# A hybrid decoder layer on 8 cores: four turns moved from TensorE to DMA, narrow matmul groups paired, a second state buffer and another order of the first loads

## The chip, the cores and the metric

The kernel runs on the 8 cores of one Trainium2 chip. Each core takes one of the 8 prompts and 16 of the 128 sample sequences; the cores don't exchange data. The metric is the device time in microseconds of the slowest core.

## The reference

One layer with two branches over x (prompt: 2048 tokens of 1024 channels per core; sample: 16 sequences of 4 tokens, so 64 rows).

```python
h = rmsnorm(x, g_pre)
q, k, v, z_a, r, glu_in, z_b, g_a, g_b = split(h @ w_in)
log_a = log_sigmoid(r @ w_a_up + b_a_up) / 16          # per token and key channel
S_t = exp(log_a_t) * S_{t-1} + k_t^T v_t ;  o_t = q_t S_t      # 4 heads, 128 x 256
y_a = (rmsnorm(o) * silu(z_a)) @ w_a_out
u = glu_a * sigmoid(glu_g);  c = causal depthwise conv (31 taps) of u
y_b = (silu(layernorm(c)) * silu(z_b)) @ w_b_out
x = x + (sigmoid(g_a) * y_a + sigmoid(g_b) * y_b) @ w_o
x = x + sigmoid(x @ w_pg) * (p @ w_pe)
y = rmsnorm(x)
```

The outputs are y for prompt and sample, the final states S and the last 30 rows of u.

## The kernel before

All products are in bf16 with sums in fp32. A core works through its tokens in two halves of 1024 tokens (`hf` 0 and 1); the 64 sample rows ride with half 0, as a ninth chunk of tokens (j = 8) of width 64. Each engine has its own instruction order written out by hand (`pe_program`, `act_program`, `dve_program`, `pool_program`, `sp_program`); semaphores (`Sig`, with `up` and `ge`) tie them together. Outputs of matmuls go to seven PSUM banks that are handed out in turn (`Banks.take`, which makes TensorE wait until the oldest bank has been read out); the eighth, `PT`, is for transposes alone.

The stages of a half, in TensorE's order, are: V (tokens on the partitions, `tm`), with r and the gate's up-projection z between; K and Q per head (channels on the partitions, `fm`); z_a; then eight chunks j of 128 tokens, each with scores (`att`), state update (`dS`), the first half of glu, the output o, the second half of glu and the convolution of channel block j - 2; then the gates g_b, the LayerNorm sums (`mean`, `msq`), z_b, y_b, g_a and y_a; then the output product with `w_o` per chunk of tokens ("wo"), and last the embedding gate ("pg", "pe") per chunk.

Weights come as slabs of 1 MB (bf16 in SBUF, read as fp32 and cast on the way) on the POOL queue, five slab buffers deep. x, the convolution's input through DRAM (`u_d`, `e_d`, `rep`), the states and the outputs go over the SP queue. TensorE transposes of 8 blocks of 128x128 (`rows_tr`, `kd_tr`) make

- h^T of both halves (`h_tr`): half 0 in the first phase, one turn per chunk; half 1 between the products g_a and y_a of half 0 (`H_GA`, `H_WA`);
- the decayed k with tokens on the partitions (`kd_tr`, one per head and half, copied from PT by ScalarE, `kd_copy`);
- the normalized o with channels on the partitions (`on_tr`, one per chunk, read out of PT by VectorE in `og`);
- x1^T, the input of the gate w_pg (`x1_tr`, one per chunk, copied by VectorE).

In the first phase chunk j of half 0 goes load, square sum on ScalarE (`h_stats`), the root on POOL (`h_rstd`), scaling on VectorE (`h_comp`), turn on TensorE, copy on VectorE, V product. ScalarE does `h_stats(j + 2)` ahead of `vcopy(j)`. The scale row g_pre is loaded already spread over 128 partitions (512 KB).

The final states of the 16 sample sequences are made in half 1, strewn between other work: `sample_dS(q)` on TensorE, `s_out(q)` on VectorE, which takes the old state in `S0f` and writes `Sout`, then on SP the store of `Sout` and the load of the next state into `S0f`:

```python
sp.wait_ge(*v_so.ge(q))
sp.dma_start(out=gss[q], in_=Sout[:]).then_inc(*e_gss.up(q))
if q < 15:
    sp.dma_start(out=S0f[:], in_=sgla[q + 1]).then_inc(*e_s0f.up(q + 1))
```

The state's share of the sample outputs (`sample_q(q)`, four matmuls with 64 stationary columns, one per head) runs in half 0, one q after each channel block of z_b and y_b.

Of the kernel before, what the change touches and what calls it, by code (L numbers as in the profile page):

```python
# [11 lines left out]
D = 1024  # L12
# [18 lines left out]

H_GA, H_WA = {3: 0, 5: 3, 7: 4}, {1: 1, 3: 2, 4: 5, 6: 6, 7: 7}
# [41 lines left out]
def build_program(known):  # L74
# [105 lines left out]

    rCV = [rT0 + 38528, rHA]
# [49 lines left out]
    e_cst, e_vec, e_gpre, e_cstb, e_wr, e_wup, e_wpe, e_sct, e_ext, e_zero = [dsig("d_" + n) for n in ("cst", "vec", "gpre", "cstb", "wr", "wup", "wpe", "sct", "ext", "zero")]  # L231
# [7 lines left out]
    e_s0f, e_gss = dsig("d_s0f"), dsig("d_gss")  # L239
# [4 lines left out]
    g_ga, g_ya, g_gb, g_yb, g_wo, g_x1, g_pg, g_pe, g_so, g_sdS = [sig("mm_" + n) for n in ("ga", "ya", "gb", "yb", "wo", "x1", "pg", "pe", "so", "sdS")]  # L244
# [4 lines left out]
    a_x1, a_pg, a_ss, a_hT, a_rl, a_rs = [sig("a_" + n) for n in ("x1", "pg", "ss", "hT", "rl", "rs")]  # L249
# [4 lines left out]
    v_wo, v_x1, v_sg, v_y, v_x2 = [sig("v_" + n) for n in ("wo", "x1", "sg", "y", "x2")]  # L254
# [15 lines left out]
    H = (0, 1)  # L270

# [14 lines left out]
    def pe_program(pe):  # L286
# [20 lines left out]

        pt_free = []
# [13 lines left out]
        def h_tr(hf, j):  # L322
            pe.wait_ge(*v_h.ge(hf, j))
            rows_tr(hrow(hf, j), 8, TS(j), g_h, (hf, j), v_hT if hf == 0 else a_hT, hf, j)
# [23 lines left out]
        def kd_tr(hf, hd):  # L348
            pe.wait_ge(*v_kdT.ge(hf, hd, len(BL[hf]) - 1))
            pt_take()  # L350
            for j in range(8):
                ins = pe.transpose(out=PT[:, j, :], in_=kdT[hd % 2][:, j * 128:(j + 1) * 128], identity=ident_b)
            ins.then_inc(*g_kdT.up(hf, hd))
            pt_free.append((a_kdec, hf, hd))

# [16 lines left out]
        def sample_q(q):  # L372

            pe.wait_ge(*e_s0b[q % 8].ge(q))
            for hd in range(4):
                ins = pe.matmul(so[hd // 2][64 * (hd % 2):64 * (hd % 2) + 64, 0:256], lhsT=qpad[:, hd, q * 64:q * 64 + 64],  # L376
                                rhs=S0b[q % 8][:, hd * 256:(hd + 1) * 256], start=False, stop=(q == 15))
            ins.then_inc(*g_so.up(q))
# [12 lines left out]
        pe.wait_ge(*e_cstb.ge())  # L391
        h_tr(0, 0)
        for hf in H:
# [7 lines left out]
            if hf == 0:  # L401
# [20 lines left out]
            else:  # L422
                pe.wait_ge(*a_hT.ge(1, 7))
# [9 lines left out]
            for hd in range(4):  # L433
# [4 lines left out]
                if hd:  # L438
                    kd_tr(hf, hd - 1)
                if hf:  # L440
                    sample_dS(S_KQ[hd])
            for c in range(8):
# [4 lines left out]
                if c == 0:  # L447
                    kd_tr(hf, 3)
# [1018 lines left out]
```

## Time and profile before

| | us |
|---|---|
| median of 3 runs | 919.88 |
| the profiled execution | 926.24 |
| its span, slowest core (core 1) | 925.1 |
| spans of all cores | 910.8 to 925.1 |
| TensorE busy on that core | 866.9 |
| VectorE / ScalarE / GpSimd busy | 485.8 / 374.3 / 134.6 |

The span is from the first to the last instruction of the core. PE is TensorE's matmul queue and PEld its loads of stationary operands, which overlap it. A busy time joins instructions that overlap, so it is less than count times mean. The granted clock of TensorE was 0.99 to 1.00 on every core.

### The profile page before, as it was taken

Reading aid. Unit: us, or ns where it says so; the run is one execution under the profiler, and the core shown is the slowest. Engines: PE = TensorE matmul, PEld = TensorE weight load, DVE = VectorE, ACT = ScalarE, POOL = GpSimd, SP = SyncE. Lnnn points to the kernel's source line nnn. Section 1 sums busy time; section 2 is a strip of 40 time slices with the busy share of each in tenths; the row PEclk is TensorE's granted clock in tenths of the full one; section 3 lists DMA queues with packets and bytes.
Section 4 is the critical chain, followed back from the end, with each engine's and each line's share of the span. In section 5 each row is a group of like instructions: output and inputs, shape, how many; then the busy total and the mean of one; then the engine's idle time right before and its main releaser. Section 6 shows DMA issues by size and latency. Waiting matters only on the chain.

```text
span 925.1 us, 17261 instructions; the slowest of 8 cores (910.8 to 925.1 us)
## 1 busy us (share of the span) xinstructions
PE 866.9 (94%) x6076; PEld 461.6 (50%) x6076; DVE 485.8 (53%) x846; ACT 374.3 (40%) x732; POOL 134.6 (15%) x201
## 2 busy tenths in 40 slices
PE   1799999999999999999999996999999999899995
PEld 0346666656565556655444442444544444344542
DVE  3469315444348233564596761365553854345468
ACT  2472445545367204432357331454452850210244
POOL 2310001011021102110273000011100000000045
PEclk9999999999999999999999997999999999999998
DMA  8997557887693696946527666688777169763004
GB/s 205 172 157 151 92 83 133 159 157 161 124 137 54 126 195 130 237 86 174 91 115 157 104 160 164 144 186 191 163 182 158 62 179 185 198 113 91 2 23 159
DMA packets 46595, 128.66 MB, mean 139 GB/s; under 512 B 13151, under 2 KB 16496, under 8 KB 40368
## 3 DMA queue, kind: packets, MB, share of 16 engines
q0 software_dynamic: 11552, 57.33, 38.9%
q1 hardware_dynamic: 34960, 70.24, 27.2%
q8 instruction: 51, 0.84, 0.4%
q14 instruction: 32, 0.26, 0.1%
HBM read 161.54 MB, written 25.02 MB: 202 GB/s over the span
## 4 chain that ended last, share of the span: by engine, by line
PE 82%; DMA 9%; DVE 4%; issue 2%; ACT 1%; POOL 1%; SPq 1%; DVEq 0%; ACTq 0%; POOLq 0%
PE ps L295 47%; PE ps L304 19%; PE ps L366 6%; DMA S0f<-sgla 5%; PE pst L318 2%; DMA slab<-wslab 2%; PE ps L621 2%; DVE Sout L917 1%; DMA u_d<-ur 1%; PE ps L535 1%; PE ps L537 1%; PE ps L385 1%; PE ps L476 1%; PE ps L376 1%; DVE za L981 1%
## 5 line engine op out<-in xcount | busy, mean ns | idle before, releaser
L295 PE MATMUL ps<-hA,slab 128*128 128x384 bf16 (+1 forms) x1472 | 242.2, 322 | 3.2 <-ACT sg L749 3.2
L295 PE MATMUL ps<-hB,slab 128*128 128x512 bf16 (+2 forms) x1088 | 231.8, 370 | 14.2 <-DVE Sout L917 14.2
L295 PEld LDWEIGHTS ps<-hA,slab 128*128 128x128 bf16 x1472 | 141.5, 98 | 94.6 <-issue 9.0
L295 PEld LDWEIGHTS ps<-hB,slab 128*128 128x128 bf16 x1088 | 104.7, 98 | 129.7 <-issue 21.9
L1148 POOL DMA_DIRECT2D slab<-wslab x48 | 28.2, 588 | 394.6 <-PE ps L295 318.0
L304 PE MATMUL ps<-slab,mT 128*128 128x512 bf16 (+1 forms) x272 | 61.3, 379 | 3.2 <-DVE mT L1104 3.2
L304 PE MATMUL ps<-slab,x1T 128*128 128x512 bf16 (+1 forms) x272 | 62.2, 379 | 0.0
L917 DVE SCALAR_TENSOR_TENSOR Sout<-S0f,Ebl,ps 128x256 f32<-128x256 f32 x64 | 26.4, 475 | 65.4 <-DMA S0f<-sgla 40.9
L366 PE MATMUL ps<-rep,wc 128*32 128x512 bf16 (+1 forms) x1024 | 58.8, 381 | 1.5 <-ACT on L764 0.9
L295 PE MATMUL ps<-za,slab 128*128 128x512 bf16 (+2 forms) x320 | 58.3, 342 | 0.0
L1152 POOL TENSOR_SCALAR small<-small 128x1 f32<-128x1 f32 (+3 forms) x51 | 24.1, 472 | 231.6 <-ACT on L760 157.8
L823 ACT ACTIVATE gT<-ps 128x352 bf16<-128x352 f32 (+2 forms) x40 | 20.8, 522 | 77.3 <-PE ps L295 72.8
L683 ACT ACTIVATE x1b<-xt 128x1024 bf16<-128x1024 f32 (+1 forms) x17 | 18.0, 1057 | 66.4 <-DVE xt L1116 66.4
L295 PEld LDWEIGHTS ps<-za,slab 128*128 128x128 bf16 x320 | 31.1, 98 | 25.3
L1081 DVE SCALAR_TENSOR_TENSOR mT<-gT,ps 128x352 bf16<-128x352 bf16 (+2 forms) x40 | 23.5, 592 | 37.8 <-PE ps L295 37.8
L981 DVE SCALAR_TENSOR_TENSOR za<-pst,vec,za 128x512 bf16<-128x512 bf16 x32 | 22.5, 746 | 39.1 <-PE pst L318 39.1
L366 PEld LDWEIGHTS ps<-rep,wc 128*32 128x32 bf16 (+1 forms) x1024 | 27.8, 96 | 30.5 <-issue 7.3
L1116 DVE SCALAR_TENSOR_TENSOR xt<-ps,xt 128x512 f32<-128x512 f32 (+1 forms) x34 | 23.5, 691 | 36.0 <-PE ps L304 36.0
L993 DVE TENSOR_TENSOR attm<-ps,cstb 128x512 bf16<-128x512 f32 x16 | 11.0, 687 | 59.8 <-PE ps L471 59.8
L304 PEld LDWEIGHTS ps<-slab,mT 128*128 128x128 bf16 (+1 forms) x272 | 26.0, 98 | 32.5 <-issue 4.3
L304 PEld LDWEIGHTS ps<-slab,x1T 128*128 128x128 bf16 (+1 forms) x272 | 26.5, 99 | 31.4 <-issue 0.8
L1014 DVE SCALAR_TENSOR_TENSOR ur<-sg,ps 128x352 bf16<-128x352 bf16 (+2 forms) x40 | 23.7, 593 | 29.8 <-PE ps L295 28.2
(163 smaller groups left out, 1142.5 us busy)
## 6 DMA issues: line engine op xcount, KB each, us to landing
slab<-wslab POOLq DMA_DIRECT2D x48, 1024.0 KB, 11.5
rep<-u_d SPq DMA_DIRECT2D x48, 257.8 KB, 4.5
xt<-x_p SPq DMA_DIRECT2D x16, 512.0 KB, 8.4
S0f<-sgla SPq DMA_DIRECT2D x16, 512.0 KB, 7.8
gss<-Sout SPq DMA_DIRECT2D x16, 512.0 KB, 6.7
y_p<-xt SPq DMA_DIRECT2D x15, 512.0 KB, 2.7
rep<-u_d SPq DMA_DIRECT2D x16, 257.5 KB, 5.7
xa<-x_p SPq DMA_DIRECT2D x8, 512.0 KB, 15.0
```

The source lines that it names most:

```text
L295: ins = pe.matmul(p[:, 0:n], lhsT=sl[:, k * 512 + off:k * 512 + off + 128], rhs=src[:, k, c0:c0 + n], start=(k == 0), stop=(k == 7))
L304: ins = pe.matmul(p[0:TS(j), 0:512], lhsT=src[:, k, col(j)], rhs=sl[:, k * 512:(k + 1) * 512], start=(k == 0), stop=(k == 7))
L318: ins = pe.transpose(out=PT[:, k, 0:rows], in_=src[0:rows, k * 128:(k + 1) * 128], identity=ident_b[0:rows, 0:rows])
L366: ins = pe.matmul(p[32 * i:32 * i + 32, 0:n], lhsT=w[0:rows, i * 8 + q, :], rhs=src, start=(q == 0), stop=(q == 7))
L823: A(out=gT[:, c, c0:c0 + n], in_=ps.of("ga", hf, c, b)[:, 0:n], func=AF.Tanh, scale=0.5).then_inc(*a_ga.up(hf, c, b))
L917: ins = STT(out=Sout[:, hd * 256:(hd + 1) * 256], in0=S0f[:, hd * 256:(hd + 1) * 256], scalar=Ebl[:, hd, 8 + q:9 + q], in1=ps.of("sdS", q, ...
L981: ins = STT(out=za[:, c::2, col(j)], in0=PT[:, c::2, :], scalar=ggla[:, c:c + 1], in1=za[:, c::2, col(j)], op0=ALU.mult, op1=ALU.mult)
L1014: STT(out=ur[j % 2][:, c0:c0 + n], in0=sg[k % 2][:, 0:n], scalar=1.0, in1=p[:, 0:n], op0=ALU.add, op1=ALU.mult).then_inc(*v_u.up(hf, j, b))
L1081: STT(out=mT[:, c, c0:c0 + n], in0=gT[:, c, c0:c0 + n], scalar=1.0, in1=ps.of("yb", hf, c, b)[:, 0:n], op0=ALU.add, op1=ALU.mult).then_inc ...
L1116: STT(out=xt[j][0:TS(j), h * 512:(h + 1) * 512], in0=ps.of("wo", hf, h, j)[0:TS(j), :], scalar=0.5, in1=xt[j][0:TS(j), h * 512:(h + 1) * 512],
L1148: pool.dma_start(out=slabs[g % NB][:], in_=wslab[n]).then_inc(*e_slab[g % NB].up(hf, SLABS[n]))
L1152: pool.tensor_scalar(out=dst, in0=src, scalar1=n * EPS, scalar2=None, op0=ALU.add).then_inc(*s_v.up(*event))
```

## The change

- **First loads.** The slab V0 goes onto the POOL queue ahead of everything else. The small constants (identity, masks, `wr`, `wup`) come over the SP queue as fp32 and are cast by VectorE. g_pre and g_final come as one row each; four matmuls with a stationary row of ones spread them over the partitions, and VectorE scales them out of PSUM. ScalarE runs `h_stats` three chunks ahead, and writes its squares into `Sb[1]` in place of the h buffer.
- **Turns by DMA.** h^T of half 1, the decayed k, o and x1^T are each turned by one DMA (`transpose=True`) from ScalarE's queue, SBUF to SBUF, 128 x 1024 bf16 for a full chunk. The turn of o goes into one buffer, `onT`, which `og` reads; the turn waits for `og` of the chunk before. x1's turn uses the two buffers `x1b`.
- **Two state buffers.** `S0f` becomes a pair. The second one lies over `wpe`, which is therefore loaded and scaled a second time in half 1. SP loads state q + 2 after `s_out(q)`.
- **Narrow groups.** `mean` and `msq` use 64 stationary columns each, and are put in the two halves of one bank; the sample chunk's two products of wo, pg and pe are put together in the same way (`both`); `sample_q` uses 32 columns per head, in four quarters of a bank, and runs four q in a row. The pair of LayerNorm sums makes ScalarE write mean and root twice, for the lower and the upper partitions.
- `sample_dS` in the chunk loop moves ahead of the second half of glu.

```diff
-                if hd:
-                    kd_tr(hf, hd - 1)
...
-            def on_tr(j):
-                pe.wait_ge(*a_on.ge(hf, j, 3))
-                rows_tr(on[j % 2], 8, 128, g_on, (hf, j), v_og, hf, j)
+            def o_done(j):
                 ps.give(("o", hf, j, 0), a_on, hf, j, 3)
                 ps.give(("o", hf, j, 1), a_on, hf, j, 3)
...
+        def both(g, sig_, a, b, src, n, freed, *fevent):
+            p = ps.take(pe, g, 0, 0, 8)
+            for k in range(n):
+                for h, sl in ((0, a), (1, b)):
+                    ins = pe.matmul(p[64 * h:64 * h + 64, 0:512], lhsT=src[:, k, 1024:1088], rhs=sl(k), start=(k == 0), stop=(k == n - 1))
...
                 for c in range(8):
-                    pe.matmul(pm[:, 0:n], lhsT=ones_b, rhs=cv[:, c, c0:c0 + n], start=(c == 0), stop=(c == 7))
-                for c in range(8):
-                    ins = pe.matmul(pq[:, 0:n], lhsT=ones_b, rhs=sq[:, c, c0:c0 + n], start=(c == 0), stop=(c == 7))
+                    pe.matmul(p[0:64, 0:n], lhsT=ones_b[:, 0:64], rhs=cv[:, c, c0:c0 + n], start=(c == 0), stop=(c == 7))
+                    ins = pe.matmul(p[64:128, 0:n], lhsT=ones_b[:, 0:64], rhs=sq[:, c, c0:c0 + n], start=(c == 0), stop=(c == 7))
...
+        def kd_turn(hf, hd):
+            act.wait_ge(*v_kdT.ge(hf, hd, len(BL[hf]) - 1))
...
+            act.dma_start(out=kdec[:, :, hd * 128:(hd + 1) * 128], in_=KDT[hf][hd % 2][:], transpose=True).then_inc(*e_kd[hd % 2].up(hf, hd))
...
+        def h_turn(hf, j):
+            act.wait_ge(*v_h.ge(hf, j))
+            act.dma_start(out=hB[:, :, col(j)], in_=hrow(hf, j)[:], transpose=True).then_inc(*e_hT[j % 2].up(j))
...
         def x1_copy(hf, j):
             act.wait_ge(*v_wo.ge(hf, 1, j))
             if j >= 2:
-                act.wait_ge(*g_x1.ge(hf, j - 2))
+                act.wait_ge(*e_x1T[j % 2].ge(hf, j - 2))
             A(out=x1b[j % 2][0:TS(j), :], in_=xt[j][0:TS(j), :], func=AF.Copy).then_inc(*a_x1.up(hf, j))
+            act.wait_ge(*a_x1.ge(hf, j))
+            act.dma_start(out=x1T[:, :, col(j)], in_=x1b[j % 2][0:TS(j), :], transpose=True).then_inc(*e_x1T[j % 2].up(hf, j))
...
+                act.wait_ge(*(v_og.ge(hf, j - 1) if j else g_dS.ge(hf, 1)))
+                act.wait_ge(*a_on.ge(hf, j, 3))
+                act.dma_start(out=onT[:], in_=on[j % 2][:], transpose=True).then_inc(*e_on.up(hf, j))
...
                 if hd >= 2:
-                    dve.wait_ge(*g_kdT.ge(hf, hd - 2))
+                    dve.wait_ge(*e_kd[hd % 2].ge(hf, hd - 2))
...
-            if q < 15:
-                sp.dma_start(out=S0f[:], in_=sgla[q + 1]).then_inc(*e_s0f.up(q + 1))
+            if q < 14:
+                sp.dma_start(out=S0f[q % 2][:], in_=sgla[q + 2]).then_inc(*e_s0f[q % 2].up(q + 2))
...
+        load_slab(0)
         pool.memset(neghalf[:], -0.5).then_inc(*o_nh.up())
-        pool.dma_start(out=cstb[:], in_=cstb_d).then_inc(*e_cstb.up())
-        pool.dma_start(out=wr[:], in_=wr_d).then_inc(*e_wr.up())
-        load_slab(0)
```

## Rows read from the trace of the kernel before

**Rows 1.** the page, busy time, share and instructions of each engine
```profile
PE 866.9 (94%) x6076; PEld 461.6 (50%) x6076; DVE 485.8 (53%) x846; ACT 374.3 (40%) x732; POOL 134.6 (15%) x201
```

**Rows 2.** waits of TensorE on the profiled core: total, times, longest
```profile
PE pst L318 <- DVE ha L857: 21.1, 8, 11.5
...
PE ps L295 <- DVE Sout L917: 14.2, 5, 8.5
```

**Rows 3.** waits of TensorE on core 0
```profile
PE ps L295 <- DVE Sout L917: 4.6, 4, 1.2
```

**Rows 4.** the chain of waits, two transfers: start, duration
```profile
2.88 18.62 DMA slab<-wslab
...
231.42 10.41 DMA u_d<-ur
```

**Rows 5.** VectorE and ScalarE in order of time, attention chunks of half 0
```profile
168.31 1.41 DVE L981 SCALAR_TENSOR_TENSOR za<-pst,vec,za 128x512 bf16<-128x512 bf16 x2 [2.33 <-PE pst L318]
...
172.53 1.57 ACT L764 ACTIVATE on<-ps,small 128x256 bf16<-128x256 f32 x4 [0.66 <-POOL small L1155]
...
182.32 1.41 DVE L981 SCALAR_TENSOR_TENSOR za<-pst,vec,za 128x512 bf16<-128x512 bf16 x2 [2.33 <-PE pst L318]
...
184.78 0.55 DVE L1014 SCALAR_TENSOR_TENSOR ur<-sg,ps 128x384 bf16<-128x384 bf16 x1
```

**Rows 6.** TensorE groups by shape: busy us, mean ns of one
```profile
L318 PE MATMUL pst<-cstb,on 128*128 128x128 bf16 x128 | 9.8, 219 | 0.0
```

**Rows 7.** TensorE in order of time, output product: start, duration
```profile
423.64 0.61 PE L318 MATMUL pst<-cstb,x1b 128*128 128x128 bf16 x8
...
424.09 3.62 PE L304 MATMUL ps<-slab,mT 128*128 128x512 bf16 x16
```

**Rows 8.** windows, LayerNorm sums: length, busy PE, PEld, DVE, ACT, POOL, clock, DMA share, GB/s
```profile
258.18:265.55 7.37, 7.37 (x50) 4.70 (x48) 2.17 (x4) 1.42 (x3) 1.73 (x4) 1.00 1.05 138
...
710.22:717.14 6.92, 6.92 (x34) 3.15 (x33) 3.29 (x7) 0.82 (x2) 0.53 (x1) 1.00 0.84 132
```

**Rows 9.** TensorE in order of time, narrow groups: start, duration
```profile
67.21 1.92 PE L419 MATMUL ps<-slab,hA 128*64 128x512 bf16 x16
...
284.97 0.41 PE L376 MATMUL ps<-S0b,qpad 128*64 128x256 bf16 x4
...
285.31 3.86 PE L295 MATMUL ps<-hA,slab 128*128 128x384 bf16 x24
```

**Rows 10.** DMA issues: count, size of one, us from issue to landing
```profile
rep<-u_d SPq DMA_DIRECT2D x48, 257.8 KB, 4.5
...
u_d<-ur SPq DMA_DIRECT2D x16, 256.0 KB, 8.4
...
S0f<-sgla SPq DMA_DIRECT2D x16, 512.0 KB, 7.8
...
xt<-x_s SPq DMA_DIRECT2D x1, 256.0 KB, 15.4
```

**Rows 11.** TensorE in order of time, first phase
```profile
33.17 0.61 PE L318 MATMUL pst<-cstb,ha 128*128 128x128 bf16 x8 [1.10 <-DVE ha L857]
...
36.60 0.61 PE L318 MATMUL pst<-cstb,ha 128*128 128x128 bf16 x8 [1.10 <-DVE ha L857]
```

**Rows 12.** TensorE, VectorE and ScalarE in order of time, K and Q of half 0
```profile
83.82 0.61 PE L352 MATMUL pst<-cstb,kdT 128*128 128x128 bf16 x8
...
85.20 0.68 DVE L964 TENSOR_SCALAR wpe<-wpe 128x2048 bf16<-128x2048 bf16 x1
...
86.90 0.30 ACT L670 ACTIVATE enb<-Lt 128x64 f32<-128x64 f32 x1
...
88.23 0.55 DVE L950 TENSOR_TENSOR kdT<-ps,ed 128x384 bf16<-128x384 f32 x1
```

**Rows 13.** the page, the copy of x1
```profile
L683 ACT ACTIVATE x1b<-xt 128x1024 bf16<-128x1024 f32 (+1 forms) x17 | 18.0, 1057 | 66.4 <-DVE xt L1116 66.4
```

**Rows 14.** waits of TensorE on core 3
```profile
PE ps L366 <- DMA reps<-e_d: 3.0, 1, 3.0
```

More of the change, by code:

```diff
@@ L306, in tm, with halves_of @@
             ps.give((g,) + ev, freed, *fevent)
+        def both(g, sig_, a, b, src, n, freed, *fevent):
[3 more added lines that the diff above has]
+                    ins = pe.matmul(p[64 * h:64 * h + 64, 0:512], lhsT=src[:, k, 1024:1088], rhs=sl(k), start=(k == 0), stop=(k == n - 1))
+                    if k == n - 1:
+                        ins.then_inc(*sig_.up(0, h, 8))
+            ps.give((g, 0, 0, 8), freed, *fevent)
+        def halves_of(name):
+            return [lambda k, t=slab(0, f"{name}{h}"): t[:, k * 512:(k + 1) * 512] for h in range(2)]
         pt_free = []
@@ L346, in z @@
                 ps.give(("z", hf, hd, b), a_Lx, hf, hd, b)
[L348 to L354, printed above, removed]
         def conv(hf, c):
@@ L389, in sample_dS @@
             ps.give(("sdS", q, 1), v_so, q)
-        pe.wait_ge(*e_cstb.ge())
+        pe.wait_ge(*v_init.ge("onesf"))
+        pe.wait_ge(*e_row.ge())
+        for i in range(4):
+            p = ps.take(pe, "row", i)
+            pe.matmul(p[:, 0:512], lhsT=onesf[0:1, :], rhs=rowf[0:1, 512 * i:512 * i + 512], start=True, stop=True).then_inc(*g_row.up(i))
+            ps.give(("row", i), v_init, "row", i)
+        pe.wait_ge(*v_init.ge("ident"))
         h_tr(0, 0)
@@ L555, in pe_program @@
                     fm("zb", g_zb, (hf, c), f"ZB{c // 4}", c % 4 * 128, hT, b, a_zb, hf, c, b)
-                if hf == 0:
-                    sample_q(c)
-                elif c in S_ZB:
+                if hf == 0 and c in (3, 7):
+                    for q in range(c - 3, c + 1):
+                        sample_q(q)
+                if hf and c in S_ZB:
                     sample_dS(S_ZB[c])
@@ L566, in pe_program @@
                     fm("yb", g_yb, (hf, c), f"WB{c // 4}", c % 4 * 128, cv, b, v_yb, hf, c, b)
-                if hf == 0:
-                    sample_q(8 + c)
-                elif c in S_WB:
+                if hf == 0 and c in (3, 6):
+                    for q in range(8, 12) if c == 3 else range(12, 16):
+                        sample_q(q)
+                if hf and c in S_WB:
                     sample_dS(S_WB[c])
@@ L916, in s_out @@
                 for hd in range(4):
[L917 removed]
+                    ins = STT(out=Sout[:, hd * 256:(hd + 1) * 256], in0=S0f[q % 2][:, hd * 256:(hd + 1) * 256], scalar=Ebl[:, hd, 8 + q:9 + q],
                               in1=ps.of("sdS", q, hd // 2)[:, (hd % 2) * 256:(hd % 2 + 1) * 256], op0=ALU.mult, op1=ALU.add)
@@ L1231, in pool_program @@
                 pool.dma_start(out=pT[:, :, HALF:HALF + 64], in_=p_s).then_inc(*e_pT.up(hf))
+            else:
+                pool.dma_start(out=wpe[:].rearrange("p a b -> p (a b)"), in_=wpe_d).then_inc(*e_wpe.up(1))
             if hf == 0:
@@ L1307, in sp_program @@
             if hf:
+                sp.wait_ge(*g_pe.ge(0, 1, 8))
+                sp.dma_start(out=S0f[1][:], in_=sgla[1]).then_inc(*e_s0f[1].up(1))
                 for q in range(6):
```

277 lines of the change are left out of this document (146 added, 131 removed).

## The prediction, made before the changed kernel was run

> **What bounds the kernel now.** I read the page first: TensorE is busy for 866.9 of the 925.1 us, no other engine for more than 53% [rows 1]. A microsecond of TensorE's work is therefore worth about a microsecond of time, unless a wait takes its place. Then TensorE's waits: the first phase, in which it waits for scaled rows of x, costs 21.1 us, 11.5 of it at one go before the first turn; the sample states cost 14.2, in five waits on `s_out` [rows 2]. These states are a matter of luck: core 0 lost 4.6 to them [rows 3]. The third view is the first phase itself: after an early start the load of slab V0 takes 18.62 us and ends at 21.5 [rows 4]. The fourth is the chunk loop, where I read who is ready when, because there the new transfers get into a loop of waits [rows 5].
>
> **The terms that go.** *Turns.* 8 for k (4 heads, 2 halves), 16 for o, 17 for x1 (9 + 8) and 8 for h of half 1: 49 turns of 8 transposes. The busy time of one is 0.61 us, 9.8 / 16 [rows 6], but its successor starts 0.45 us after it [rows 7], as the ends overlap. I take 0.45: 49 x 0.45 = 22.1 us; by busy time it would be 29.9, the far bound. The copies out of PSUM (ScalarE for k and h, VectorE for x1) vanish as well, beside other work, worth nothing.
>
> *LayerNorm sums.* They take 7.37 and 6.92 us [rows 8]. Two groups of 64 stationary columns do run side by side in this kernel: the 16 matmuls of 512 columns in V's sample product take 1.92 us [rows 9], where 16 of full width take 3.62 [rows 7]. So half goes: 7.1 us. The sample chunk's wo and pg are each that very case, 1.7 us each; pe, with 4 matmuls instead of 16, 0.4: together 3.8 us.
>
> *sample_q.* Now one q takes 0.34 us (284.97 to 285.31) [rows 9]; four abreast, 4 matmuls of 256 columns should take a quarter of 4 x 0.11 (0.22 for 512 columns [rows 7], halved): 16 x (0.34 - 0.11) = 3.7. I take 3.5.
>
> *State buffers.* The state load, 7.8 us in the median [rows 10], leaves the chain from one `s_out` to the next; what stays is the store of `Sout`, issued at the same time before. Of 14.2 us I leave 2: 12.2 us. Bounds: 4.6 (core 0's) to 14.2.
>
> *Start.* V0 is issued about 2 us earlier and has no 512 KB row block beside it; against that stand the fp32 constants and x, which share the engines with it. I take 2.5 us, between 0 and 5. After V0 the chunks come every 3.43 us (33.17 to 36.60) [rows 11], with TensorE waiting 1.10 in each. With the sums three chunks ahead, what is late next is VectorE's copy and scaling, near 3.0: 0.43 on six chunks, 2.5 us. The four fp32 matmuls lie in the 11.5 us of waiting [rows 2]; if h_comp(0, 0) waited on them, V0 would cover it up to 21.5. Together 5, bounds 0 and 9.
>
> Sum: 22.1 + 7.1 + 3.8 + 3.5 + 12.2 + 5 = 53.7 us.
>
> **The terms that come.** The unknown is L, issue to landing of one turn of 256 KB. No row shows a turning DMA. The nearest rows of that size: 4.5 us for `rep`, 8.4 for `u_d<-ur` (median), 15.4 for one load in a crowded queue [rows 10]. I take 6, near the first, since a turn stays within SBUF, and keep 4.5 to 15.4. The Trainium skill, "DMA: Bandwidth & Descriptors", Latency and other measured facts, has 261 GB/s for a turning DMA with gaps; by it the data alone would take 1.0 us, an estimate, and every loss below would be nil.
>
> *o.* ScalarE finishes the normalized o of a chunk at 174.1; VectorE's `og` now starts at 182.32, and one chunk later than 168.31, so the period is 14.0 [rows 5]. From `og` to the first `ur` are 2.46 us (182.32 to 184.78), and TensorE's glu bank hangs on that. With the turn and the waits gone the period becomes some 13.1, and the loop L + og + wc + ur + tanh + the copies of o, L + 6, must fit: L up to 7 costs nothing. Above it each of 14 chunks loses L - 7. At 6: 0. ScalarE waits for `og` of the chunk before ahead of the issue, with the convolution's evacuation behind it; at L = 6 that `og` is past.
>
> *k.* The turn of head 0 is issued behind ScalarE's decay of head 3, which ends at 87.2, and VectorE wants the buffer back at 88.23 for head 2 [rows 12]. TensorE starts head 2 at 83.8 [rows 12] and has seven banks, K and Q of head 2 and one block more; three blocks take 3.7 us, the 3.86 of [rows 9] less the overlapping end, so seven last 8.6 us, to 92.4. The loss is 87.2 + L + 0.7 - 92.4 = L - 4.5: 1.5 us. In half 1 blocks are wider and it starts at about 5.8: 0.5. Behind VectorE's wait stand only evacuations of K and Q. Together 2.
>
> *x1.* Two buffers give a turn every (L + 1.1)/2, with the copy's 1.06 [rows 13]: 3.55 at L = 6, while wo takes 3.45 a chunk. The tanh of pg stands behind the last copy on ScalarE; TensorE has seven banks, about 7 us. No loss up to L = 7.8. h of half 1 is turned beside g_a and y_a and first used after wo and pg of half 0, 17 chunks of 3.45 us and more later: nil. If that cover went, it would cost L once.
>
> *wpe.* In half 1 its scaling on VectorE, 0.68 us [rows 12], follows the last wo sum, 0.69, and TensorE waits for it before the first pg: 1.6 us with the semaphores. The load itself has the whole of g_a, y_a and wo as cover.
>
> *Last convolution of half 0.* Its input goes `ur` to DRAM (10.41 us in the chain [rows 4]) and back; core 3 lost 3.0 us there [rows 14]. Turns of o share the engines: 3 us, from 0 to 8.
>
> *LayerNorm chain.* ScalarE's 3 means took 1.42 us in half 0 [rows 8]; there are now 3 more, and 3 more exponentials, 2.8 us later, against a bank reserve of about the same: 1 us.
>
> Sum: 2 + 1.6 + 3 + 1 = 7.6. Net 46.1 us: from the profiled 926.2 (span 925.1 and 1.1 around it) to 880. The median, 919.9, is 6.4 lower, but what lifts the profiled run is mostly core 1's long state waits (14.2 against 4.6), which go with the change; I put the median at 880 as well.
>
> **Rivals.** *A, as summed:* 880, with 868 to 893. Chance 0.60. *B, moderately slow turns:* L = 8.4, the row of `u_d<-ur`. o: 14 x 1.4 = 19.6; x1: cadence 4.75, 7 x 1.3 = 9 less 7 of bank cover, twice, 4; k: 3.9 + 2.6 - 2 = 4.5. 880 + 28 = 908. For it: in the chunk loops other transfers already fill the engines. Chance 0.15. *C, the turns become the bound:* L = 10.4, the length of that transfer in the chain [rows 4]. o: 14 x 3.4 = 48; x1: cadence 5.75, 7 x 2.3 - 7 = 9, twice, 18; k: 5.9 + 4.6 - 2 = 8.5. 880 + 74 = 954, slower. It breaks even at L near 8.9 and is 2% slower from 9.75. Against it: 14.0 us of period is long, and the `rep` loads land in 4.5. Chance 0.14. The Trainium skill, "VectorE: DVE Perf Modes", The three transpose paths, gives 1309 ns for a 128x128 block through the DMA and 390 by TensorE; if the eight blocks of a turn went one after another, that is 10.5 us, an estimate, and case C. *D, less is saved than the edits say:* the narrow groups don't run side by side in their new forms (the sums alternate between two sources), 14.4 us: 880 + 14 = 894. Against it stands V's sample product, which alternates too. Chance 0.11.
>
> **Numbers.** A measurement tells 2%, 18 us, from no change, so faster is below about 901.5 and slower above 938. Faster: A 0.60, D 0.11 and 0.03 of B = 0.74. Within: 0.12 of B and 0.02 of C. Slower: 0.12. The range, 862 to 920, takes in A with its bounds (no losses, and 10 us more of turns and start, gives 862), D and most of B; it leaves out C.
>
> **What would show it.** Turns: issue to landing of the DMAs out of `on`, `kdT`, `x1b`, against 7; waits of TensorE on glu banks in the chunk loop, on K banks at head 3, and at the first pg. State: `Sout` no longer ended by `S0f`. Sums: 3.7 and 3.5 us per half. First V product before 21.6 us and chunks every 3.0. The forecast is wrong if L is above 8, or if the turns slow slabs or `rep` so that TensorE waits on DMAs beyond 3 us.

## The result: 3.4% slower

The changed kernel takes 952.65 us in the median of 4 runs (948.98 to 956.31), the kernel before, in the same session, 922.76. The ratio is 1.034, with a 95% interval of 1.026 to 1.043: slower. Forecast were 880 us and a range of 862 to 920. Some executions of either kernel are disturbed by a lower clock on one die; ratios, and the medians of the experiments below, are of undisturbed runs (the 922.76 has one disturbed run in it, without which it is 919.88).

The page of the changed kernel (core 7, the slowest): first the busy time of each engine with its share of the span, then two of the rows by slice, tenths of TensorE's busy share and of its granted clock.

```profile
span 954.9 us, 16501 instructions; the slowest of 8 cores (924.1 to 954.9 us)
...
PE 849.6 (89%) x5696; PEld 437.8 (46%) x5696; DVE 477.5 (50%) x848; ACT 363.0 (38%) x726; POOL 138.7 (15%) x199
...
PE   4899996998899999645959999989999999999996
...
PEclk9999997999999999778988999999999999999998
```

TensorE did lose work: 866.9 us busy before [rows 1], 849.6 now. But it now idles for 105 us of the span, and the holes lie together, in slices 17 to 21 of 40 (382 to 501 us): the end of half 0. The granted clock is low there as well. What TensorE waits for (line, releaser, us in total, times, longest):

```profile
PE ps L307 <- ACT gT L847: 22.8, 2, 14.0
PE ps L307 <- ACT sg L766: 16.5, 7, 8.5
PE ps L635 <- ACT FT L867: 13.4, 1, 13.4
PE ps L316 <- DVE mT L1141: 9.9, 2, 8.0
PE pst L343 <- DVE ha L883: 8.5, 8, 2.2
PE ps L412 <- DMA rowf<-row: 8.4, 1, 8.4
PE ps L383 <- DVE Sout L953: 3.3, 3, 1.7
```

`Sout` has shrunk from 14.2 us [rows 2] to 6.9 in all its groups, of which the largest is shown. Three waits on ScalarE have come in its place: `gT` (the evacuation of g_a, 22.8 us in only two waits), `sg` (the tanh of glu in the chunk loop) and `FT` (the tanh of pg). ScalarE is busy for 38% of the span; it is late without being loaded. Its timeline around the two `gT` waits shows why (start, us, engine, line, instruction; ACTq is ScalarE's queue issuing a DMA; in brackets the idle time before):

```profile
368.82 1.23 ACTq L655 DMA_TRANSPOSE hB<-hb  x1
370.21 1.06 ACT L651 ACTIVATE Sb<-xb 128x1024 bf16<-128x1024 f32 x1 [1.10 <-DVE hb L883]
370.31 7.71 ACTq L655 DMA_TRANSPOSE hB<-hb  x1
...
378.17 1.06 ACT L651 ACTIVATE Sb<-xb 128x1024 bf16<-128x1024 f32 x1 [6.81 <-issue]
...
383.15 15.78 ACTq L655 DMA_TRANSPOSE hB<-hb  x1
399.08 1.06 ACT L651 ACTIVATE Sb<-xb 128x1024 bf16<-128x1024 f32 x1 [19.76 <-issue]
...
400.14 2.27 ACT L847 ACTIVATE gT<-ps 128x384 bf16<-128x384 f32 x6
...
412.39 10.16 ACTq L655 DMA_TRANSPOSE hB<-hb  x1
422.71 1.06 ACT L651 ACTIVATE Sb<-xb 128x1024 bf16<-128x1024 f32 x1 [20.30 <-issue]
...
423.76 2.27 ACT L847 ACTIVATE gT<-ps 128x384 bf16<-128x384 f32 x6
```

Issuing a turn takes ScalarE's queue from 1.23 to 15.78 us. "issue" as releaser names no other engine, but only a part of such an idle time is the issue itself: of the 19.76 us before 399.08 it is 15.78, and of the 20.30 before 422.71 it is 10.16; in the rest ScalarE stood before the turn, waiting for the row of h that it was to turn. Six evacuations of `gT` are queued behind a turn and run in one go at 400.14, and again at 423.76; TensorE finds no free bank until then. Its two lines that end these waits:

```profile
400.75 8.32 PE L307 MATMUL ps<-hA,slab 128*128 128x352 bf16 x40 [8.84 <-ACT gT L847]
...
424.38 13.44 PE L307 MATMUL ps<-za,slab 128*128 128x352 bf16 x72 [14.00 <-ACT gT L847]
```

The DMA issues of the same stretch, 368 to 446 us (count, KB each, median us to landing):

```profile
slab<-wslab POOLq DMA_DIRECT2D x4, 1024.0 KB, 14.7
xb<-x_p SPq DMA_DIRECT2D x5, 512.0 KB, 15.7
xt<-x_p SPq DMA_DIRECT2D x4, 512.0 KB, 23.5
...
hB<-hb ACTq DMA_TRANSPOSE x8, 14.6
```

The same loads in the kernel before (core 1, 360 to 412 us):

```profile
xt<-x_p SPq DMA_DIRECT2D x6, 512.0 KB, 11.8
xb<-x_p SPq DMA_DIRECT2D x5, 512.0 KB, 6.5
```

The next half's x (`xb`) and the residual's x (`xt`) land 9 and 12 us later than before, the slabs little later (14.7 against 12.1), and single turns land 40.6 and 44.7 us after their issue. The eight turns are a sixth of the bytes of these 78 us, but take more of the 16 DMA engines' time than the slabs (packets, MB, share of 16 engines; first the turns' queue, then the slabs'):

```profile
q10 hardware_dynamic: 7392, 1.84, 45.4%
q0 software_dynamic: 1005, 3.93, 32.7%
```

I forecast the turns of h to cost nothing.

**Where the time went, stage by stage.** I cut both traces (core 1 before, core 7 after) at the same instructions of TensorE. Lengths in us:

| stage | before | after |
|---|---|---|
| start to r(0) | 49.0 | 45.9 |
| r(0) to the first scores | 81.2 | 79.5 |
| chunk loop of half 0 | 127.9 | 145.0 |
| LayerNorm sums to the first y_a | 104.1 | 98.0 |
| y_a/g_a to wo (h's turns) | 48.8 | 81.9 |
| wo, pg of half 0 | 74.6 | 83.6 |
| r(1) to the first scores | 102.8 | 90.3 |
| chunk loop of half 1 | 121.7 | 122.7 |
| sums to y_a, half 1 | 96.1 | 89.7 |
| y_a to wo, half 1 | 43.5 | 44.6 |
| wo to the end | 75.3 | 73.7 |

Six stages gained, together 31 us; three of half 0 lost 59, and two of half 1 lost 1 each. The stretch with h's turns differs by core: 56.6 to 81.9 us after, 72.6 in the median, against 48.8 to 49.9 before. The slowest core has the worst of it; the median loss is 24 us.

### The profile page after: what moved, and what is told of

Its sections match the earlier page's. It is cut to its first block, busy times and chain, and to the rows that moved or that the text cites. A ratio compares the mean times of both kernels' runs of the same rounds, so it can differ in the third digit from the quotient of the medians.

```text
span 954.9 us, 16501 instructions; the slowest of 8 cores (924.1 to 954.9 us)
## 1 busy us (share of the span) xinstructions
PE 849.6 (89%) x5696; PEld 437.8 (46%) x5696; DVE 477.5 (50%) x848; ACT 363.0 (38%) x726; POOL 138.7 (15%) x199
## 2 busy tenths in 40 slices
DMA packets 97796, 141.02 MB, mean 148 GB/s; under 512 B 64354, under 2 KB 67682, under 8 KB 91571
## 3 DMA queue, kind: packets, MB, share of 16 engines
q10 hardware_dynamic: 51232, 12.72, 12.3%
## 4 chain that ended last, share of the span: by engine, by line
PE 66%; DMA 17%; DVE 5%; ACT 4%; issue 3%; ACTq 2%; POOL 1%; SPq 1%; DVEq 0%; POOLq 0%
PE ps L307 41%; PE ps L316 14%; DMA hB<-hb 4%; DMA x1T<-x1b 4%; PE ps L383 4%; DMA gss<-Sout 3%; DMA onT<-on 3%; PE ps L635 1%; ACTq L655 1%; DMA u_d<-ur 1%; DVE Sout L953 1%; DVE ha L883 1%; ACT on L777 1%; ACT x1b L697 1%; PE ps L554 1%
## 5 line engine op out<-in xcount | busy, mean ns | idle before, releaser
L307 PE MATMUL ps<-hA,slab 128*128 128x384 bf16 (+1 forms) x1472 | 246.5, 327 | 26.3 <-ACT sg L766 16.5
L307 PE MATMUL ps<-hB,slab 128*128 128x512 bf16 (+2 forms) x1088 | 228.8, 368 | 0.8 <-ACT hA L758 0.8
L1185 POOL TENSOR_SCALAR small<-small 128x1 f32<-128x1 f32 (+3 forms) x51 | 29.4, 576 | 270.1 <-ACT on L777 170.0
L316 PE MATMUL ps<-slab,mT 128*128 128x512 bf16 x256 | 56.8, 385 | 9.9 <-DVE mT L1141 9.9
L316 PE MATMUL ps<-slab,x1T 128*128 128x512 bf16 x256 | 59.8, 388 | 1.9 <-DMA x1T<-x1b 1.9
L1017 DVE SCALAR_TENSOR_TENSOR za<-onT,vec,za 128x512 bf16<-128x512 bf16 x32 | 22.6, 747 | 55.3 <-DMA onT<-on 55.3
L847 ACT ACTIVATE gT<-ps 128x352 bf16<-128x352 f32 (+2 forms) x40 | 19.6, 524 | 72.6 <-PE ps L307 72.5
L316 PEld LDWEIGHTS ps<-slab,mT 128*128 128x128 bf16 x256 | 25.3, 99 | 41.4 <-issue 12.4
L1188 POOL TENSOR_TENSOR small<-small,neghalf 128x1 f32<-128x1 f32 (+3 forms) x51 | 40.2, 788 | 10.7 <-POOL small L1185 10.7
L316 PEld LDWEIGHTS ps<-slab,x1T 128*128 128x128 bf16 x256 | 25.4, 100 | 34.3 <-issue 5.8
L1029 DVE TENSOR_TENSOR attm<-ps,con 128x512 bf16<-128x512 f32 x16 | 11.0, 689 | 58.5 <-PE ps L490 58.4
```

The lines of the kernel that those rows point to most:

```text
L307: ins = pe.matmul(p[:, 0:n], lhsT=sl[:, k * 512 + off:k * 512 + off + 128], rhs=src[:, k, c0:c0 + n], start=(k == 0), stop=(k == 7))
L316: ins = pe.matmul(p[0:TS(j), 0:512], lhsT=src[:, k, col(j)], rhs=sl[:, k * 512:(k + 1) * 512], start=(k == 0), stop=(k == 7))
L847: A(out=gT[:, c, c0:c0 + n], in_=ps.of("ga", hf, c, b)[:, 0:n], func=AF.Tanh, scale=0.5).then_inc(*a_ga.up(hf, c, b))
L1017: ins = STT(out=za[:, c::2, col(j)], in0=onT[:, c::2, :], scalar=ggla[:, c:c + 1], in1=za[:, c::2, col(j)], op0=ALU.mult, op1=ALU.mult)
L1185: pool.tensor_scalar(out=dst, in0=src, scalar1=n * EPS, scalar2=None, op0=ALU.add).then_inc(*s_v.up(*event))
L1188: pool.tensor_tensor(out=dst, in0=dst, in1=neghalf[0:dst.shape[0], 0:dst.shape[1]], op=ALU.pow).then_inc(*s.up(*event))
```

## The experiments

Theories. **T**: the DMA turns cost more than they save, and only at three places, h of half 1, o, and x1 of half 0, while start, state buffers and narrow groups are worth what I forecast. For h the cost could be the hold on the issuing queue (**T1**) or the waits for late landings (**T2**).

**All four turns back on TensorE.** The edit puts `kd_tr`, `on_tr`, `x1_tr`, `h_tr` of half 1 and their copies back as they were; everything else stays changed.

> The changed kernel with all four turns (k, o, x1, h of half 1) made by TensorE again; start order, two state buffers and narrow groups stay. Theory T (the turns by DMA cost more than they save, the other parts are worth what the stage lengths show: start 3, sums 6 to 7 per half, states some 10): 890 to 902 us, faster than the kernel before. Rival R1 (the other parts of the change are worth nothing or cost time as well, the two-buffer order or the lower clock among them): 915 us or more.

903.6 us (904.6 over all four executions), ratio 0.980 (0.978 to 0.983). T by its sign, though 1.6 us above its window. The rest of the change is worth 18 us, and the DMA turns cost 49. The forecast's own terms for that rest come to 29 (53.7 less 22.1 for the turns, less 1.6 and 1), so it was not worth what I forecast in full. Stages of core 4, the slowest: start 44.4, half 0's loop 128.2, y_a to wo 49.5, wo and pg 70.3; r(1) to scores 92.1. But half 1's loop is 127.1 against 121.7: part of what the states gave core 1 comes back there. The median over the cores' spans falls from 916.4 to 901.3.

**Only h of half 1 back.**

```diff
-            act.wait_ge(*v_h.ge(hf, j))
-            act.dma_start(out=hB[:, :, col(j)], in_=hrow(hf, j)[:], transpose=True).then_inc(...)
+            act.wait_ge(*g_h.ge(hf, j))
+            A(out=HT[hf][:, :, col(j)], in_=PT[:, :, 0:TS(j)], func=AF.Copy).then_inc(...)
```

> The changed kernel with only the eight turns of h of half 1 back on TensorE. Theory T (they alone cost the 33 us by which the stretch from g_a to wo became longer, and the x1 stretch, 9 us, is a cost of its own): 915 to 922 us. Rival R2 (that stretch is slow because of the slabs and the loads of x, whoever turns): no less than 945 us.

934.6 us, ratio 1.013 (1.008 to 1.018). The stretch falls from 81.9 to 49.4, so R2's reason is out, but T's total is missed: it falls by 18, not by 33. The 33 were one core's (the median of the cores' spans falls by 14, from 941.8 to 927.7), and the slowest core of this run is another, with longer chunk loops (149.9 and 136.2 us against 145.0 and 122.7), where o is still turned by DMA.

**h and o back; k and x1 stay on DMA.**

> The changed kernel with the turns of h of half 1 and of o back on TensorE; k and x1 stay on DMA. Theory T (o's turns cost the 17 us of the chunk loop of half 0 and about nothing in half 1): 898 to 906 us. Rival R3 (the chunk loop is longer for another reason, the paired state work or the conv input, and o saves its 7 us): 922 us or more, no better than with h alone back.

909.7 us, ratio 0.986 (0.983 to 0.989). o cost 25 us, in both loops (149.9 to 129.5, 136.2 to 124.8 on the slowest cores; 146.6 to 128.4, 128.4 to 123.3 in the median of the cores); that half 1's loop falls too is against T. T's direction holds, its 906 was too low: x1 of half 0 costs 15 us in its stage, which is 85.1 on the slowest core against 70.3 with all back (11 in the median of the cores, 81.4 against 70.5). The turns of x1 in this kernel, half 0 first:

```profile
407.51 1.68 ACTq L705 DMA_TRANSPOSE x1T<-x1b  x1
...
410.96 8.88 ACTq L705 DMA_TRANSPOSE x1T<-x1b  x1
423.86 1.06 ACT L703 ACTIVATE x1b<-xt 128x1024 bf16<-128x1024 f32 x1 [12.97 <-DMA x1T<-x1b]
424.99 1.23 ACTq L705 DMA_TRANSPOSE x1T<-x1b  x1
...
432.55 1.81 ACTq L705 DMA_TRANSPOSE x1T<-x1b  x1
...
435.64 10.81 ACTq L705 DMA_TRANSPOSE x1T<-x1b  x1
```

Two slabs are issued at 432.05. The turn of 432.55 lands after 16.9 us, the next is held for 10.81 and lands after 14.7; between, at 424.99, 427.51 and 430.03, turns land after 3.1 and hold 1.23. In half 1, where no slab is loaded any more, all eight hold 1.23, and seven of them land after 3.1 or 3.2, one after 4.6; the window 836 to 870:

```profile
x1T<-x1b ACTq DMA_TRANSPOSE x8, 3.1
```

So L is no constant. It is 3.1 us with little beside it, and 15 to 17 us here beside loads. The turn of 432.55 lands 1 us after the later slab. But it is not slabs alone: the turn of 407.51 lands at 423.8, 12.6 us after the slab beside it, when the last of the loads that SyncE had issued was nearly through (424.8). The pg tanh stands behind these turns on ScalarE, and TensorE waits 15.4 us for it at one go.

**Extra turns that nobody waits for.** The kernel before, its TensorE turns kept; beside each of h's, a DMA turn out of `za`, which is at rest. Half 1 works on what these turns write, and so on other values.

```diff
-            A(out=HT[hf][:, :, col(j)], in_=PT[:, :, 0:TS(j)], func=AF.Copy).then_inc(...)
+            A(out=Sb[1][:]..., in_=PT[:, :, 0:TS(j)], func=AF.Copy).then_inc(...)
+            act.dma_start(out=hB[:, :, col(j)], in_=za[:, 0, 0:1024], transpose=True).then_inc(*e_dm[j].up())
```

> The kernel before, with TensorE's turns of h of half 1 kept (their copy goes to a scratch), and beside them eight DMA turns of a bf16 array that is at rest, issued by ScalarE at the places of the changed kernel's; nobody waits for their data but r(1), 80 us later (so half 1 works on other values). Theory T1 (the instruction holds ScalarE's queue, the evacuations of g_a wait behind it): 25 to 40 us slower than the kernel before, 945 to 960 us. Rival T2 (it is the late landing that costs, through the waits of h_comp and of those behind it): within 5 us of the kernel before.

956.5 us, ratio 1.037 (1.031 to 1.043). The stretch takes 82.1 us on the slowest core, 67.2 to 82.1 over the cores and 71.9 in the median, as in the changed kernel (72.6), though no engine waits for a landing. T1's number; T2 as the only cause is out. Three cores also wait 6.0 to 10.8 us for a load of x (`xb`); the five that don't still take 67.2 to 77.0 us. The longest hold, and TensorE's wait behind it:

```profile
381.35 21.59 ACTq L645 DMA_TRANSPOSE hB<-za  x1
...
403.39 1.06 ACT L640 ACTIVATE hb<-xb 128x1024 bf16<-128x1024 f32 x1 [20.11 <-issue]
```

```profile
405.06 1.33 PE L296 MATMUL ps<-hA,slab 128*128 128x352 bf16 x4 [16.11 <-ACT gT L827]
```

**Only two extra turns**, those of chunks 0 and 4.

> As the run with eight extra DMA turns, but with only two of them, those of chunks 0 and 4, some 40 us apart (half 1 works on other values in those two chunks). Theory P (a turn is held at issue while the one before it has not landed; among slabs and loads of x that takes 15 to 45 us): both issue within some 2 us although one lands late, total within 5 us of the kernel before. Rival Q (each turn is held while other loads fill the engines): at least one hold of 8 us and more, total 10 to 20 us slower.

940.3 us, ratio 1.017 (1.012 to 1.022). Half of P came true. Both turns hold the queue for 1.32 us, although they land after 33.4 and 14.7:

```profile
362.92 1.32 ACTq L647 DMA_TRANSPOSE hB<-za  x1
...
394.20 1.32 ACTq L647 DMA_TRANSPOSE hB<-za  x1
```

So a slow landing doesn't hold a queue by itself; on ScalarE's queue every hold of over 5 us, in all these runs and on all cores, is that of a turn issued while the one before was still some 7 us or more from landing (here the second was issued 2.1 us before it). But that is not enough for a hold: in the changed kernel, on seven of the eight cores, a turn of x1 was issued 9.6 to 26.2 us before an earlier turn landed, and held 1.2 to 1.5 us. And the holds shown here end 1.1 to 15.6 us before that landing. What ends a hold stays open. P's price is wrong, though: on the slowest core the stretch is still 59.3 us against 48.8, with no long hold and no one waiting for a turn. ScalarE's waits there (340 to 440 us) name a load of x; core 7, then core 1, which has the most of it:

```profile
ACT hb L640 <- DMA xb<-x_p: 11.8, 1, 11.8
```

```profile
ACT hb L640 <- DMA xb<-x_p: 19.9, 2, 15.6
```

The cores split by it. Cores 3 and 4 have no such wait, and their stretches are 48.8 and 49.1 us; the six others wait 9.0 to 19.9 us for `xb` and take 54.0 to 63.8. Before, no core waits over 2.6 us for it. That is a third way in which a turn costs: a load beside it can land late, even where the turn holds nothing, and ScalarE stands in front of that load with the evacuations behind. Why two cores escape it, one of them with a turn that took 31.0 us to land, the run doesn't say. The total lies inside Q's 10 to 20 us, by another mechanism than Q's.

**h's turns issued by SyncE**, all others on TensorE.

```diff
                 for j in range(3, 6):
+                    h_turn(1, j - 3)        # sp.wait_ge(v_h), sp.dma_start(..., transpose=True)
                     load_xr(1, j)
```

> All turns on TensorE but those of h of half 1, which are DMA turns issued by SyncE, between its own loads of x; ScalarE's queue holds none. Theory T1 alone (only the hold on the issuing engine's queue costs): the stretch from y_a's first product to wo falls from 82 to about 50 us, total 900 to 907 us. Rival T2 (with two h buffers VectorE waits for the landings, 20 us and more each, and the products' sums behind it): the stretch stays at 65 to 80 us, total 920 to 937 us.

931.1 us, ratio 1.010 (1.006 to 1.013), the stretch 70.3 us on the slowest core (61.4 to 70.3, median 63.9): the total is in T2's window, and T1 alone is out. No turn holds ScalarE's queue, and VectorE waits for the landings. But that cause doesn't stand alone here: SyncE's queue is held instead (9.56 us by its second turn, 16.08 by its sixth), with the loads of x behind it, and ScalarE waits for these. On every core one turn was held for 5.5 to 12.1 us with no other in flight, behind five loads of x. The waits of VectorE and ScalarE, 349 to 421 us:

```profile
DVE hb L897 <- DMA hB<-hb: 32.2, 3, 12.7
```

```profile
ACT Sb L672 <- DMA xb<-x_p: 41.3, 4, 16.1
```

TensorE's waits there:

```profile
PE ps L307 <- DVE FT L1153: 13.9, 2, 11.6
PE ps L316 <- DVE mT L1155: 7.6, 1, 7.6
```

With two `hb` buffers VectorE needs a turn's landing before it may write the next row block, and the g_a/y_a sums are queued behind that. In order of time both waits of `FT`, 13.9 us, end right behind a row of h that waited for a landing; the 7.6 us end behind one that waited for the load of x. So T1 is enough for 23 us in the median of the cores (the extra turns), T2 for 13.9 us on this core, and its price by itself no run shows. In the changed kernel they overlap: VectorE waits 45.6 us for these landings, 21.6 of it while ScalarE's queue is held. The Trainium skill, "DMA: Bandwidth & Descriptors", Issuing engines are not separate DMA queues, says that DMAs from different engines share the 16 DMA engines, and that issuing from several engines saves only issue time, "usually small relative to the DMA itself". The first half agrees with this run, where the turns of another issuer land late as well (22.8 us for the fifth); the second does not hold for a turn issued behind another, whose issue took 15.78 of its 44.7 us in the changed kernel.

**Only o by DMA.**

> All turns on TensorE (as in the run that came to 904.6) but those of o, which are DMA turns as in the changed kernel. Theory O1 (o's turns land late among slabs and rep loads; VectorE waits for them ahead of the ur that frees the glu banks): 920 to 930 us, both chunk loops longer, by some 20 and 5 to 11 us. Rival O2 (the chunk loop got longer only because k's or x1's turns are in the queue too): 900 us or less, the 7 us of o's turns saved.

927.8 us, ratio 1.005 (1.002 to 1.008): 24 slower than with all back. O1. Half 0's loop is 147.2 us (128.2 with o on TensorE), half 1's 130.2 (127.1), although half 1's turns land later (median 10.8 us against 7.9). Half 0:

```profile
PE ps L308 <- ACT sg L787: 18.7, 7, 9.1
...
DVE za L1038 <- DMA onT<-on: 25.2, 5, 10.1
```

The chain is the one of the forecast: turn, `og`, `ur`, glu bank. It is struck by single late turns (five waits), not by the median.

**o by DMA, `og` behind `ur`.** VectorE's `og(j - 1)` moves from ahead of `build_wc(j - 1)` to behind the last `ur` of chunk j.

> As the run with only o turned by DMA, but VectorE's og of a chunk stands behind the ur of the next chunk instead of ahead of it, so that nobody's ur waits for a turn. Theory O1 (the place of the wait costs, not the turn): the loops return to 128 and 127 us or a little less, total 898 to 906 us. Rival O3 (the turns slow the convolution's loads and stores, or hold ScalarE's queue): stays above 915 us.

917.9 us, ratio 0.992 (0.990 to 0.995). Between the two theories, and neither's number. The `sg` waits of half 0 fall from 18.7 to 2.0 us and its loop to 136.5: the place of VectorE's wait was 11 of its 19 us. A new wait came, ahead of the scores' product on the convolution's evacuation:

```profile
PE ps L506 <- ACT hB L779: 6.6, 5, 4.5
```

ScalarE issues turn j only after `og(j - 1)`, since `onT` is single, and `cv_copy` is queued behind; with `og` later, this wait ends later. Half 1's loop is 131.3: there `s_out` stands behind `og`, and TensorE's waits for `Sout` are 10.0 to 12.6 us on the cores, against 5.0 to 7.1 with all back. So the later place of `og` moved a part of the cost. How much of the 14 us against all back is left for the turns themselves isn't settled.

**The fastest version:** k by DMA in both halves, x1 by DMA in half 1 alone, the rest on TensorE.

> The changed kernel with h, o and half 0's x1 turned by TensorE; k in both halves and x1 in half 1 stay DMA turns. Theory T (a turn by DMA pays where no slab is in flight or the product behind it has reserve): k saves 1.7 us a half, x1 of half 1 saves 3.6, so some 897 to 900 us against 904.6 with all turns on TensorE. Rival (the turns of k cost as much as they save once the rest is back): 903 to 907 us.

899.1 us, ratio 0.972 (0.968 to 0.976): 2.8% faster than before, 4.5 us better than with all turns on TensorE, or 7.6 by the ratios (the kernel before, measured beside each, took 2.8 us longer here). The stages agree with the 7.6: r(0) to the first scores takes 79.5 us (81.2 with all back), r(1) to the first scores 90.3 (92.1), wo to the end 73.6 (77.4). That is 3.8 us for eight turns of x1, 0.47 each, and 1.7 and 1.8 for four of k, 0.45 each, just what I took for one.

```profile
PE 850.9 (95%) x5960; PEld 449.3 (50%) x5960; DVE 483.6 (54%) x857; ACT 372.8 (42%) x734; POOL 135.1 (15%) x199
```

Three parts of it were then undone, one at a time.

> As the fastest version so far (k and half 1's x1 by DMA, the rest on TensorE; fast runs at 899), but with one buffer for the old state, loaded after each s_out as before the change. Theory S (the stage lengths: 102.8 us against 92.1 between r(1) and the first scores): 909 to 912 us, TensorE waiting on Sout 12 us more. Rival (the states' loads only move the wait, the store of Sout ends it): within 4 us of 899.

One state buffer: 912.0 us, ratio 0.987 (0.980 to 0.994). 12.9 us worse, 10.5 of them between r(1) and the first scores. Theory S by its total and its stage, though TensorE's waits for `Sout` grow by 9 us on the slowest cores, not by 12. TensorE's waits for `Sout` on core 3, the slowest:

```profile
PE ps L309 <- DVE Sout L969: 10.1, 2, 7.8
...
PE ps L498 <- DVE Sout L969: 2.6, 1, 2.6
...
PE ps L385 <- DVE Sout L969: 2.2, 3, 0.7
```

Over the cores the sums of these waits are 6.6 to 17.0 us with one buffer, 5.3 to 6.5 with two, and 4.6 to 14.2 before, where all cores but core 1 had 8.2 or less (median 5.8). The second buffer removes the excess of unlucky cores and leaves a floor of 5 to 6 us that the others had already. How many are unlucky differs: before it was core 1 alone (102.8 us between r(1) and the first scores, all others 92.1); here it is four of eight (100.8 to 103.1, the others 90.3 to 91.4), and the median of the cores' spans is 10 us longer (904.5 against 894.4). One such core in an execution is enough to set the time.

> As the fastest version so far, but with LayerNorm's sums over 128 columns each, first all of the mean and then all of the squares, as before the change. Theory (narrow groups run side by side, 3.5 us a half): 905 to 907 us. Rival (the chain behind the sums sets the time, whatever their length): within 2 us of 899.

Full-width sums: 911.2 us, ratio 0.986 (0.980 to 0.991), worse by 12.1, more than both theories gave. The two stages that hold the sums grow by 3.6 and 3.3 us, 6.9 together, as forecast. On the slowest core, 5, half 1's chunk loop before them is 9.5 us longer, 5.6 of it in one wait for `Sout` that no other core has; the median of the cores' spans grows by 8.3 (894.4 to 902.7). So some 7 us are the sums' and the rest is mostly one core's bad luck.

> As the fastest version so far, but sample_dS in half 1's chunk loop stands after the convolution, as before the change. Theory D (the new place, ahead of the second half of glu, makes TensorE wait on Sout and is why the chunk loop of half 1 takes 125 to 127 us against 121.7): 895 to 897 us. Rival (the loop's length has another cause, the paired state loads ahead of rep on the queue): 898 us or more.

The old place of `sample_dS`: 904.8 us, ratio 0.979 (0.973 to 0.985), longer by 5.7 where 2 to 4 shorter was expected, though its interval overlaps that of the fastest version. By its total D missed, but its stage bears it out. The edit touches only the chunk loop of half 1, and there the shortest loop of the cores is 121.6 us, as in the kernel before and both runs with extra turns, which have the old place too; with the new place it is 122.7 to 123.4 (the changed kernel, all back, h and o back, only o by DMA, the fastest version). The median of the cores falls from 124.8 to 122.2, and their waits for `Sout` to 2.8 to 5.7 us. So the new place is a loss of 1 to 2 us. The total went the other way in half 0, whose loop this edit doesn't touch: 130.2 us in the median against 128.0. Over the kernels that have TensorE's turns of o this median lies between 127.2 and 130.2, and what moves it stays open.

## Why the prediction was wrong, by its own steps

**The step that failed most** is the sentence on h of half 1: "turned beside g_a and y_a and first used after wo and pg of half 0 ... nil. If that cover went, it would cost L once." It asked when the data is used, and that was long after, indeed. It cost 24 us in its stage in the median of the cores and 33 on the slowest, by three ways, none of which is the data's use: the issue holds ScalarE's queue with TensorE's evacuations behind it (shown by the extra turns), h_comp needs the buffer back (seen in the run with turns from SyncE, beside late loads), and the loads of x get slower (shown by the two extra turns). What each of the three takes in the changed kernel, where they overlap, is not shown. My own rule, to name what is queued behind, I applied to the waits that the change adds, but not to the DMA issue itself, which I took as free.

**L = 6 for all turns.** Measured medians in the changed kernel: 3.2 us (x1), 4.6 (k), 9.9 (o), 14.6 (h). No value describes all. I had rows for both ends, 4.5 and 15.4 [rows 10], and took the low one because a turn stays within SBUF. What decides is what else is on the engines, and the load of the 15.4 was issued at 411.79, less than a microsecond after the stretch where h's turns went, among the same loads. The Trainium skill, "VectorE: DVE Perf Modes", The three transpose paths, by which I had an estimate of 10.5 us for eight blocks, gives more than the 3.1 us that an undisturbed turn took; the 1.0 us estimated from "DMA: Bandwidth & Descriptors", Latency and other measured facts, gives less. In a crowded stretch both are too low for the late ones.

**o: "L up to 7 costs nothing".** Here only the size was off. The loop turn, `og`, `ur`, tanh is real (the `sg` waits). By the formula L = 9.9 would have cost 41 us; measured were 24 net, 31 with the 7 us of TensorE's turns that were saved, almost all in half 0. In half 1 turns landed later and cost 3 there (5 in the median and 11 on the slowest core between h back and h and o back): its reserve per chunk would be larger than I took it, which no run measures.

**x1: "no loss up to L = 7.8".** True in half 1, where it gave its 3.8 us. Missed in half 0: +14.6 us in its stage, 10.6 in the total (909.7 against 899.1), since loads came in among the turns twice, a slab with SyncE's loads and then two slabs, and a turn was held each time.

**k: a loss of 2 us.** There was none; L was 4.6 in the median and the four turns gave 1.7 and 1.8 in the halves, in full. The term was added up wrongly besides: a loss in half 1 that starts at L = 5.8 is 0.2 at L = 6, not 0.5.

**Last convolution of half 0.** 3 us taken for its input. TensorE's waits for it are 0 to 2.7 us over the cores of the changed kernel (median 2.0), and were 0 to 3.3 before (median 1.4): less than 1 us came.

**Start.** 5 us taken, 3.1 came in the changed kernel and 4.3 in the fastest version. The half of it that I gave to V0 is nil in the changed kernel: the first V product starts at 21.74, against a forecast of before 21.6 and a load that ended at 21.5 [rows 4]; in the fastest version it starts at 21.05. The other half holds, chunks now come every 2.85 us instead of 3.43 [rows 11], but for one of 3.91.

**Clock.** I had no term for it. In the stretch of h TensorE is busy for 49.2 us and was granted 0.83 of full speed, where with all turns on TensorE it had 1.00 (stretch, its length, PE, PEld, DVE, ACT, POOL busy with counts, granted clock, DMA share, GB/s; the changed kernel, then the one with all turns back):

```profile
368.30:450.20 81.90, 49.23 (x290) 29.41 (x288) 33.26 (x56) 11.71 (x25) 8.76 (x18) 0.83 1.10 134
```

```profile
353.20:402.70 49.50, 47.54 (x348) 31.43 (x347) 32.26 (x55) 19.84 (x32) 8.80 (x18) 1.00 0.75 172
```

A granted clock below 1 means that part of the stretch ran at 1.2 GHz instead of 2.4. In the window 411 to 425, nearly all of it a wait, it was 0.65; in the next 15 us of work 0.87. I read the clock as a consequence of the waits that makes the work behind them dearer, and this is argued, not shown: no run here changes it alone.

**States.** 12.2 forecast, and 12.9 by undoing the buffer. The size holds for the slowest core; but I left 2 us of waits where 5 to 6 stay, and against a core without the excess, such as core 0 of before [rows 3], the second buffer gives about nothing.

**What held.** The sums (7.1 and 6.9), the sample chunk's wo, pg and pe (3.8 and 4.3 in their stage), a turn's worth (0.45 and 0.45 to 0.47). sample_q gave 3.2 for 3.5: four q now take 0.55 us, where one took 0.34. With wide sums the stage is only 1.1 us shorter than before, so some 2 us were lost in it again, for the 1 of the LayerNorm chain; no run takes them apart. wpe shows as some 2 us at the end, for 1.6. Half 1's chunk loop, for which the sum has no term, is 127.1 us with all turns back against 121.7 before, on the slowest cores; 1 to 2 of these 5 us are the new place of `sample_dS`.

**The rivals.** C gave 954 us and a chance of 0.14, and the result is 952.65. It was not C that came: C had o at 48, x1 at 18 and k at 8.5, with h at nil; the medians say o 25, x1 of half 0 11, h 18, k less than nil. C's warning was right in kind, that turns cost by landing late; its break-even near L = 8.9 no run tests, as L is not one number. That its 954 us is so near the result is luck. The 0.74 on faster was mostly A with one quiet L throughout. D, that the narrow groups don't run side by side, is refuted for the sums by the wide ones.

## What to carry to other kernels

Before a DMA is added, ask not only who needs its data and when, but what stands behind the issue on the issuing engine, and what it is the second of its kind to: here one turn behind another held a queue for up to 21.6 us with evacuations behind it. Take a transfer's landing time from the stretch where it will run; the same 256 KB turn took 3.1 us after the last slab and 44.7 among slabs and loads. Move to DMA only the turns whose stretch is quiet or whose product has reserve, and leave the rest on the bottleneck engine at 0.45 us: that version is 2.8% faster than before, the full one 3.4% slower.

## What the runs showed of the hardware

- A DMA turn of 128x1024 bf16 within SBUF, with no slab in flight: 3.1 us from issue to landing (seven of eight in half 1 of the run with h and o back), of which its issue takes 1.23 us of the issuing engine's queue.
- A turn issued while the one before is far from landing can hold ScalarE's queue: 7.71, 15.78, 10.16 us in the changed kernel, 21.59 in the run with extra turns; but one issued 26.2 us before a landing held 1.42 (core 6 of the changed kernel). Two turns 31 us apart, landing after 33.4 and 14.7 us, held 1.32 us each. On SyncE's queue a turn was held for 6.25 us with no other in flight, behind five loads of 512 KB.
- Loads in flight keep a turn back: 16.9 us for a turn issued behind two slabs (1 MB each), the later of which landed 1 us before it; 33.4 us for one issued together with a slab that had landed 20.6 us before it, with loads of x and the next slab following. Whether it waits for its place on the DMA engines or for descriptors isn't settled by these runs.
- The turn's packets are small. In the changed kernel they are more than half of all packets and 12.72 of 141.02 MB (queue, packets, MB, share of 16 engines):

```profile
q10 hardware_dynamic: 51232, 12.72, 12.3%
```
